# Moving two rounds of attention scores within TensorE's order in a two-block transformer kernel

### Which function is being tuned?

```python
def block(args):                       # one block of 128 queries, all keys
    qblk, qp = args
    z = jnp.einsum('bhqd,bhkd->bhqk', qblk, kh) * scale
    strict = kpos[None, :] < qp[:, None]
    log_beta = jax.nn.log_sigmoid(z)
    log_keep = jnp.where(strict, jax.nn.log_sigmoid(-z), 0.0)
    between = lax.cumsum(log_keep, axis=log_keep.ndim - 1, reverse=True) - log_keep
    w = jnp.where(strict, jnp.exp(log_beta + between), 0.0)
    return jnp.einsum('bhqk,bhkd->bhqd', w, vh)
```

### What does the change do?

In each of the four pairs of both layers, the scores of the first round move from the slot's first quarter to its second, and those of the second round from the third quarter to the second. Both now stand behind the fourth transpose of the pair before (pair 0 has none before it). The third round, the transposes and the orders of the other engines stay.

```diff
         for p in range(4):
             first = 4 * (18 + 2 * p)
-            for i, when in enumerate((0, 2, 5)):
+            for i, when in enumerate((1, 1, 5)):
                 at(first + when, op="sb_qk", p=p, i=i, last=p == 3 and i == 2)
             for i in range(5):
                 at(first + 6 + i, op="sb_t", p=p, i=i)
             out_ = at(first + 11, op="sb_pv", p=p, i=0)
             at(first + 12, op="sb_o", p=p, of=out_)
```

### What does the profiler show before the change?

The page is one execution under the profiler, slowest core; times in us unless marked ns, Lnnn a source line. Parts: engine busy times, 40 slices in busy tenths (PEclk is TensorE's granted clock), DMA queues, the critical chain, the costliest instruction groups (busy, mean ns, idle before and its releaser), DMA issues.

```text
span 1546.1 us, 23494 instructions
## 1 busy us (share of the span) xinstructions
PE 1530.1 (99%) x8781; PEld 1293.7 (84%) x8781; DVE 1060.1 (69%) x1778; ACT 821.3 (53%) x1403; POOL 180.1 (12%) x146
## 2 busy tenths in 40 slices
PE   8999999999999999999999999999999999999998
PEld 7777888877888778898989888888788898989987
DVE  6886557566776876875858555775785875848653
ACT  5556533545655864645445335664874645545332
POOL 3001222032000313010100011000223010000001
PEclk9999999999999999999999999999999999999999
DMA  5211223322221113332332323212112233232331
GB/s 184 70 56 55 82 93 98 109 96 82 82 82 56 55 55 96 109 106 86 103 98 99 109 82 104 88 55 82 55 56 82 83 109 109 83 109 82 109 110 55
DMA packets 127300, 135.83 MB, mean 88 GB/s; under 512 B 2458, under 2 KB 120804, under 8 KB 127204
## 3 DMA queue, kind: packets, MB, share of 16 engines
q1 hardware_dynamic: 126048, 133.18, 26.8%
q0 software_dynamic: 288, 1.05, 0.2%
q10 hardware_dynamic: 868, 0.31, 0.1%
HBM read 132.43 MB, written 2.10 MB: 87 GB/s over the span
## 4 chain that ended last, share of the span: by engine, by line
PE 89%; DVE 4%; ACT 3%; issue 3%; POOL 1%; DMA 1%; DVEq 0%; SPq 0%; ACTq 0%; POOLq 0%
PE U L2002 19%; PE U L2004 19%; PE U L2003 19%; PE Z L2353 3%; PE Z L2354 3%; PE Z L2352 3%; PE U L2047 2%; PE U L2049 2%; PE U L2048 2%; PE U L2354 1%; PE U L2352 1%; PE U L2353 1%; PE Z L2242 1%; PE O L2294 1%; PE Z L2227 1%
## 5 line engine op out<-in xcount | busy, mean ns | idle before, releaser
L2002 PE MATMUL U<-MH,WL 128*128 128x512 f32 x848 | 336.7, 397 | 1.9 <-DVE tb L1648 1.7
L2004 PE MATMUL U<-MH,WH 128*128 128x512 f32 x848 | 330.6, 390 | 0.0
L2003 PE MATMUL U<-ML,WH 128*128 128x512 f32 x848 | 330.3, 389 | 0.0
L1165 DVE TENSOR_TENSOR WL<-raw,WH 128x1024 fp32r<-128x1024 f32 x181 | 234.7, 1296 | 81.3 <-ACT WH L654 72.3
L2002 PE MATMUL U<-XH,WL 128*128 128x512 f32 (+1 forms) x600 | 238.6, 398 | 1.5 <-DVE WL L1492 1.1
L2004 PE MATMUL U<-XH,WH 128*128 128x512 f32 (+1 forms) x600 | 232.5, 388 | 0.0
L2003 PE MATMUL U<-XL,WH 128*128 128x512 f32 (+1 forms) x600 | 232.0, 387 | 0.0
L654 ACT ACTIVATE WH<-raw 128x1024 fp32r<-128x1024 f32 x197 | 205.7, 1048 | 19.1 <-PE Z L2354 16.7
L2002 PEld LDWEIGHTS U<-MH,WL 128*128 128x128 f32 x848 | 159.2, 188 | 43.4 <-issue 8.5
L2004 PEld LDWEIGHTS U<-MH,WH 128*128 128x128 f32 x848 | 159.2, 188 | 34.0
L2003 PEld LDWEIGHTS U<-ML,WH 128*128 128x128 f32 x848 | 159.4, 188 | 31.8 <-issue 0.7
(11 more groups left out here) (306 smaller groups left out, 3060.7 us busy)
## 6 DMA issues: line engine op xcount, KB each, us to landing
raw<-in_w_ff SPq DMA_DIRECT2D x64, 1024.0 KB, 5.4
raw<-in_w_in SPq DMA_DIRECT2D x24, 1024.0 KB, 5.1
raw<-in_attn_w_in SPq DMA_DIRECT2D x9, 1024.0 KB, 5.3
raw<-in_pool_w_in SPq DMA_DIRECT2D x8, 1024.0 KB, 5.3
raw<-in_w_o SPq DMA_DIRECT2D x8, 1024.0 KB, 5.0
raw<-in_attn_w_out SPq DMA_DIRECT2D x4, 1024.0 KB, 5.2
raw<-in_pool_w_out SPq DMA_DIRECT2D x4, 1024.0 KB, 5.0
xin<-in_x SPq DMA_DIRECT2D x2, 1024.0 KB, 6.5
```

The source lines that it names most:

```text
L1165: v.tensor_tensor(w_slot(WL, t, shape), src, w_slot(WH, t, shape).bitcast(F32), ALU.subtract).then_inc(lo_done, 1)
L2002: mm(o, wl, xh, start=first, stop=False, **kw)
L2003: mm(o, wh, xl, start=False, stop=False, **kw)
L2004: return mm(o, wh, xh, start=False, stop=last, **kw)
```

### How fast was the old version?

| what | value |
|---|---|
| time, median of 3 runs | 1547.84 us (1547.67 to 1548.05) |
| profiled execution's own time | 1547.81 us |
| its span | 1546.1 us |
| TensorE matmul busy | 1530.1 us (99%) |
| VectorE busy | 1060.1 us (69%) |
| ScalarE busy | 821.3 us (53%) |
| granted TensorE clock | 1.0 |
| stick-breaking stretch of the first such layer, 494 to 583 us | TensorE busy 87.92 of 89.00 us |
| the same of the second, 1061 to 1150 us | TensorE busy 88.16 of 89.00 us |

### What was predicted before the run?

TensorE was taken as all but full, waiting for the scanned scores' way through ScalarE and VectorE; 2.8 + 1.6 - 0.4 = 4.0 us slower gave 1551.8 us, range 1548.0 to 1554.5 us.

### Did it help?

Change in run time: +0.29%.

The changed kernel takes 1552.3 us (median of 9 runs, 1552.2 to 1553.04) against 1547.84 us: 4.46 us or 0.29% more, ratio 1.0029 with a 95% interval of 1.0021 to 1.0038.

A forecast was written before the change was run, and what follows sets the result against it.

The forecast's parts named there:

- the late first round: In every pair the first round is issued one quarter tile later, about 1.4 us at the pace of the other products.
- The second round doesn't profit from coming sooner: In pair 0 VectorE starts on the second round only after the first, so issuing it earlier helps nothing.
- take the delay whole: In pair 0 the serial chain through ScalarE and VectorE makes the transpose about 1.4 us later, 2.8 us over two layers.
- ScalarE's slack of 0.87 us: In later pairs, softplus ahead of the eviction for the value products: 0.1 to 0.5 us wait per pair, 1.6 in all.
- The saved change between scores and tile products: One score round less between tile products saves TensorE 0.2 us a pair, 1.6 us; a fourth counted, 0.4 us.
- The way to the other side: ScalarE and VectorE absorb the delay, restarts save 1.6 us, transposes' waits vanish: 1544.0 us; faster by over 0.2% given 0.08.
- the old waits of the transposes: TensorE's waits before transposes, 1.1 us a layer, which vanish only in the strongest case for a faster kernel.

### Why was the prediction right?

The forecast was 4.0 us slower, 1551.8 us, by the late first round; 1552.3 us was measured, 4.46 us slower.

**The main cause is the later first round.** With it alone the kernel lost 4.57 us, with the earlier second round alone 0.15 us (within the noise), with both 4.46 us. The second round doesn't profit from coming sooner: VectorE takes it after the first.

**Pair 0 was said to take the delay whole, 1.4 us in each of two layers, 2.8 us.** That is what it did. There the way from the first scores through three ScalarE passes, VectorE's guard, scans and subtraction for two rounds and a last exp to the transpose in the next slot is all serial; it lasted 16.14 us before and 16.13 after, and it began a quarter tile (six products of 0.23 us) later; TensorE reaches its end 1.38 us later. With the change in pair 0 alone the kernel lost 2.81 us. TensorE's new waits for it, 1.3 us before the third round and 0.2 us at the second transpose, are only where the late chain is met first.

**In pairs 1 to 3 ScalarE's slack of 0.87 us was said to run out before the value products, with 0.1 to 0.5 us of wait a pair, 1.6 us in all.** The waits came, 0.37 to 0.45 us each, 2.5 us over six slots. What these pairs cost in the end is 4.46 - 2.81 = 1.65 us, the difference of two medians from different comparisons; by the traces it is 0.14, 0.21 and 0.54 us for pairs 1, 2 and 3, 0.9 us a layer. That this total is close to the forecast's is in part luck: only in pair 1 does ScalarE's eviction, which the value products need, decide what is lost; pairs 2 and 3 lose as much with that wait taken away, by a path that the forecast did not have (below).

**The saved change between scores and tile products was the mis-sized term.** It was put at 0.2 us a pair, 1.6 us, and a fourth of it, 0.4 us, was counted. With the two rounds in one piece TensorE saves more, 0.41 us in pair 1's slot, and in this kernel that was worth nothing that can be measured: the change with the rounds in one piece (4.46 us) and the later first round alone (4.57 us) cost the same, because the saved time lies ahead of the waits and lengthens them. Counting none of it would have given 4.4 us. Where the wait behind it is taken away it does count: with ScalarE's eviction moved ahead of the weight tile's conversion, pair 1's stretch is 0.38 us shorter than before the change.

**What was not foreseen: a second wait behind the first in the slots whose tile has two results.** With ScalarE's eviction moved ahead of the conversion, the waits of 2.5 us before the value products vanished and only 0.9 us came back, nearly all of it in pair 1; waits for VectorE's read of the first result, 0.4 and 0.7 us in each layer, stood behind them, and pairs 2 and 3 still cost 0.20 and 0.52 us. The late first round holds up VectorE's order as well as ScalarE's.

**The way to the other side was to have the other engines absorb the delay and the old waits of the transposes vanish, 1544.0 us.** The other engines did not absorb it, and the old waits stayed at 1.1 us in either layer. In pair 0 the old wait, 0.41 us before and 0.42 after, is the end of the serial chain itself. The other three, 0.20 to 0.24 us each, close a short loop of a transpose, its eviction, the exp that ScalarE has in line behind it, and the next transpose, which the order of the scores does not touch. The chain of the kernel before has it in pair 1:

```profile
528.42 0.60 ACT pt L823
529.02 0.95 ACT W L816
...
530.02 0.66 PE T L2267 x4
```

### What carries over to other kernels?

When work moves within a full engine's order, follow what it starts, not what it costs: a start that heads a serial chain with no slack takes its delay to the end, and an earlier start for the second of two pieces that the next engine serves in turn was worth nothing here. Look for the chain's length in both traces; the same length from a later start points to the cause, and the change made in that one place confirms it. A wait that vanishes pays only up to the next wait behind it, and time saved just ahead of a wait becomes wait.

### What did the runs show of the hardware?

Passing from the scores (64-row matmuls) to the 128-row tile products costs TensorE time: the chain has 0.43 us for the first product after the scores of pair 1 before the change, and 0.23 us for a product in a run of them. Two rounds in one piece saved 0.41 us between the same two points of the slot. The Trainium skill, in "TensorEngine Tiling (Array Packing)", section "Key Properties", says that a change of the tiling mode drains TensorE; the trace agrees with it in direction, with those 0.20 us more, though no row shows the drain itself. About half of the 0.41 us is that first product; most of the rest lies where the scores begin, which start 0.53 us after the transposes ahead of them (514.38 to 514.91 us), while a tile product there starts after 0.36 us (518.33 to 518.69).
